# A two-layer attention, HGRN and mixture-of-experts encoder: a shorter router, other early loads, and a gather by sixteen products of 32 columns

## The chip, the cores and the metric

The kernel runs on one core of one Trainium2 chip. A core has TensorE (PE in the rows; its weight loads are listed apart, as PEld), VectorE (DVE), ScalarE (ACT), GpSimd (POOL) and SyncE (SP), which here issues nearly all transfers. The metric is the device time of one execution in microseconds; lower is better. Everything is computed in float32, and each float32 product of the program appears in the trace as two weight loads and two matmuls.

## The reference, cut to what matters

```python
DEPTH, D_MODEL, SEQ = 2, 1024, 256
N_EXPERTS, TOP_K, D_EXPERT = 32, 2, 512            # 4 groups of 8 experts

def _hier_moe(xf, w_rg, b_rg, w_re, b_re, w_gate, w_up, w_down):
    p_g = softmax(xf @ w_rg + b_rg); p_top, g_top = lax.top_k(p_g, 1)
    logits_e = ...                                  # the 8 logits of the chosen group
    w_top, e_top = lax.top_k(jax.nn.softmax(logits_e, axis=-1), TOP_K)
    w_top = w_top / jnp.sum(w_top, axis=-1, keepdims=True)
    weights = p_top * w_top
    ...
    # for every expert e and its tokens hb:
    #     (silu(hb @ w_gate[e]) * (hb @ w_up[e])) @ w_down[e], scaled and summed

def reference(x, ...):
    for l in range(DEPTH):
        h = _rmsnorm(x, attn_norm_g[l])
        x = x + _mixer(h, ...)          # window attention and HGRN, gated, then w_out
        h = _rmsnorm(x, ffn_norm_g[l])
        x = x + _hier_moe(h, ...)
    return _rmsnorm(x, final_norm_g)
```

## The kernel before, in words

Each of the two layers has a mixer and an expert stage. The order of the work on every engine is written out by hand, and the engines meet through counting semaphores (`inc` and `wait`). SP issues the weight loads in one fixed order; each waits until its place is free, and a load that waits holds up those behind it.

**The mixer** is 21 units of products with `w_in` (lines 554 to 582), window attention in four groups (`scores`, `sink_max`, `probs`, `prob_turn`, `pv`), the HGRN part in eight steps, and then `up_attn`, `up_hgrn`, `merge` and `mix_out`, which multiplies by `w_out` and writes token tile 0 and two halves of token tile 1. `x`, with 128 tokens to a tile, takes the sums (`mixed`).

**The router** (`mix_and_route`) turns the new `x` (`turn_mixed`, `turned_mixed`), multiplies it by the router's weights (`logits`), computes one over the root of the mean square (`squares_mixed`, `root`, `inverse_root`), and for each token tile picks the group and the two best experts (`route`, 14 VectorE instructions up to `mask_in`). `places` sums the masks, so that each token gets a number in its expert, and `select` makes from that number a matrix `sel` of 128 tokens by 32 slots. The three matmuls of `stay_warm` (line 749) compute nothing that is used.

**An expert** (lines 872 to 907 on TensorE) has 32 slots. `gather` (line 768) multiplies `sel` by `x`: for each token tile four products, each with 32 columns of weights and 256 moving columns, which write four groups of 32 output partitions side by side. The weights of an expert are loaded so that partition p holds features 8p to 8p+7, so `gather` reads `x` as `"p (f c) -> p c f"`: neighbours in the moving operand lie eight floats apart. ScalarE copies the result (`rows_out`), TensorE turns it (`rows_turn`, line 777), and VectorE scales it into `hs` (`tokens_in`, line 1782). `gate_up` multiplies `hs` by the gate and up weights, ScalarE and VectorE make the hidden values (`gate_out`, `hidden`), TensorE turns them (`hid_turn`, which reads every second float), and `down` multiplies by the down weights. `sel_turn` and `add_up` bring the result of the expert before back to its tokens. TensorE's order in expert e is: `gate_up` of e, `sel_turn` of e, `add_up` of e-1, `gather` of e+1, `hid_turn` of e, `rows_turn` of e+1, `down` of e.

**The loads of the experts**: gate, up and down weights are 2 MB each, 6 MB for an expert, 32 experts to a layer. The first three experts and a part of the fourth are loaded during the mixer. Then SP follows the list of lines 464 to 467: `(4, 0, ("gu_mm", 1))` reads "gate weights of expert 4, once one `gate_up` is done". The places of gate and up of expert 7 are those of expert 5, so their loads wait for six `gate_up`. From expert 8 on a loop issues the loads of expert e behind `gate_up` and `down` of expert e-2.

Of the kernel before, what the change touches and what calls it, by code (L numbers as in the profile page):

```python
# [56 lines left out]
OVER_E = 28  # L57
LOOP_E = 6
# [56 lines left out]
def constants():  # L115
# [23 lines left out]
    put("falling", np.arange(NE, 0, -1)[None])  # L139
# [4 lines left out]
def layers_program(nc, t):  # L144

    ctx = ExitStack()
    with ctx:
# [78 lines left out]
        hrow = qd[:, :, :].rearrange("p h s -> p (h s)")[:, 0:256]  # L226
# [37 lines left out]
        gexp = cut(hvf, 680, NT, GROUPS)  # L264
        grid = cut(ogf, 0, MAX_OVER, NE)
# [5 lines left out]
        ss, rs0, rstd, rs1, rs2, ssh = sm(0), sm(2), sm(4), sm(6), sm(28), sm(30)  # L271
# [20 lines left out]
        SPREAD_B = OB[0][:, 0:S]  # L292
        LB = UB
# [14 lines left out]
        for n, per in (("raw_turned", 4), ("spread_mm", 1), ("turned", 4), ("unit_mm", UNITS), ("qk_turned", 3), ("score_mm", 4), ("prob_turned", 4),  # L308
                       ("pv_mm", 4), ("kend_turned", 2), ("state_mm", 2), ("at_mm", 8), ("at_turned", 8), ("o_mm", 8),
                       ("y_turned", 2), ("ua_mm", 4), ("uh_mm", 4), ("wout0_mm", 2), ("wout_mm", WO_PARTS), ("logit_mm", 2), ("pos_mm", 2), ("count_mm", 1),  # L310
                       ("gather_mm", NE), ("rows_turned", NE), ("gu_mm", NE), ("hid_turned", NE), ("down_mm", NE),
# [3 lines left out]
                       ("unit_seen", UNITS), ("sigmoid", 16), ("squares", 4), ("prob_exp", 4), ("f_log", 4), ("kend_exp", 1),  # L315
                       ("kendT_in", 2), ("state_in", 2), ("ek_exp", 16), ("qc_exp", 2), ("osq", 2), ("prob_out", 4), ("at_out", 8),
                       ("e2exp", 2), ("rows_in", NE), ("gu_seen", NE), ("hidT_in", NE), ("y_in", NE), ("selT_in", NE),

                       ("raw_in", 3), ("raw_last", 1), ("rstd_in", 1), ("diag_in", 1), ("norm_in", 2), ("xn_in", 2), ("yn_in", 2), ("fin_in", 2), ("h_in", 4), ("roped_in", 1), ("qkT_in", 3), ("sunk", 4), ("prob_in", 4),
                       ("ya_in", 4), ("unit_done", 4), ("f_in", 4), ("b_in", 4), ("kend_in", 1), ("ek_in", 16),  # L320
                       ("qe_sub", 2), ("qe_in", 2), ("at_in", 8), ("y_ready", 2), ("yT_in", 2),
                       ("merged_in", 4), ("x_mixed", 3), ("x_done", 4), ("e2sub", 2), ("mask_in", 2), ("wr_in", 1), ("sel_first", 1),
                       ("route_in", 1), ("sel_in", NE), ("hs_in", NE), ("hid_in", NE), ("selw_in", NE),
                       ("mean_in", 5), ("root_log", 5), ("root", 5),
# [7 lines left out]
                                                "hidT", "rows", "rows_turned", "selw", "sel_turned", "selT", "down", "y", "sum", "sp_past", "act_past", "dve_past")}  # L332
# [35 lines left out]
        def _(sp):  # L368
# [19 lines left out]
            def wait_used(l, n):  # L388
# [6 lines left out]
                elif n < W_IN_LOADS:  # L395
                    wait(sp, "unit_mm", l, min(2 * n + 2, UNITS))
                elif n == W_IN_LOADS:
                    wait(sp, "ua_mm", l, 4)
                elif n == W_IN_LOADS + 1:
                    wait(sp, "uh_mm", l, 4)  # L400
                else:
                    wait(sp, "wout_mm", l, n - W_IN_LOADS - 1)
# [17 lines left out]
            for l in range(DEPTH):  # L420
# [92 lines left out]
        def _(pe):  # L513
# [5 lines left out]
            def turn_mixed(l, parts):  # L519


                for g in parts:
                    tt, q = g // 2, g % 2
                    if g != 1:
                        wait(pe, "x_mixed", l, (1, 1, 2, 3)[g])
                    if g >= 2:
                        wait(pe, "h_in", l, g - 1)
                    for c in range(4):
                        m = pe.transpose(TB[q][:, P * c:P * c + P], x[:, tt, P * (4 * q + c):P * (4 * q + c) + P], ident)
                    inc(m, "turned")  # L530
# [162 lines left out]
            def up_attn(l, i):  # L693
# [6 lines left out]
                for a in range(2):  # L700
# [4 lines left out]
                inc(m, "ua_mm")  # L705
# [13 lines left out]
            def mix_out(l, tt, halves, chunks=range(KC)):  # L719

                for c in chunks:
# [11 lines left out]
                    if (tt, half) == (1, 1) and c % 4 == 3:  # L733
                        inc(m, "wout_mm")
                    if (tt, half) != (1, 1) and c == KC - 1:
                        inc(m, "wout0_mm")

            def logits(l, tt, chunks=range(KC)):
                for c in chunks:
                    if c % 4 == 0:  # L740
                        wait(pe, "h_in", l, 2 * tt + c // 4 + 1)
# [7 lines left out]
            def stay_warm(l):  # L749

                wait(pe, "x_mixed", l, 3)
                for _ in range(3):
                    pe.matmul(OB[1][:, :], ident, const[:, 0:512], start=True, stop=True)
# [14 lines left out]
            def gather(b, tiles=range(NT)):  # L768

                for tt in tiles:  # L770
                    for q in range(4):
                        m = pe.matmul(part(GB, 0)[32 * q:32 * q + 32, :], sel[:, b, tt, :],  # L772
                                      x[:, tt, :].rearrange("p (f c) -> p c f", c=KC)[:, 2 * q:2 * q + 2, :],
                                      start=(tt == 0), stop=(tt == NT - 1))
                return m

            def rows_turn():

                for half in range(2):
                    m = pe.transpose(part(GB, 1)[:, P * half:P * half + P], hrow[:, P * half:P * half + P], ident)  # L780
                return m
# [60 lines left out]
            def overflow(l):  # L842
# [3 lines left out]
                with pe.If(over > 0):  # L846
                    wait(pe, "selT_in", l, OVER_E + 1)
                    with pe.Fori(0, MAX_OVER) as j:
                        with pe.If(j < over):
                            pe.wait_ge(ov["sel"], j + 1)  # L850
                            gather(1).then_inc(ov["gather"], 1)
                            pe.wait_ge(ov["rows"], j + 1)
                            rows_turn().then_inc(ov["rows_turned"], 1)
# [1167 lines left out]
```

## Time and profile before

| | us |
|---|---|
| median of 3 runs | 1395.8 (1393.84 to 1395.89) |
| the profiled execution | 1391.4 |
| its span, first to last instruction | 1389.6 |
| TensorE busy | 1177.1 |
| VectorE busy | 517.1 |
| ScalarE busy | 350.4 |
| granted TensorE clock, mean share of full | 0.962 |

The chain of waits follows the execution back from its last instruction. It puts 52% of the span on TensorE and 36% on transfers, which are almost all loads of up weights into the buffers that the rows call `late`. The program's names in the rows are those of buffers: `score` is the PSUM bank of the gather and of gate and up, `qT` holds `hs`, `ft` holds `sel` and the hidden values, `yaT` the gate and the weighted `sel`, `turn` two banks for turned values and for `down`.

### The profile page before, as it was taken

The numbers are of one execution on the slowest core, as the hardware profiler recorded it, in microseconds if no ns is written. First come the engines' busy times: TensorE is split into PE (matmuls) and PEld (weight loads), VectorE is DVE, ScalarE is ACT, GpSimd is POOL, SyncE is SP. The second block draws the span as 40 slices with busy tenths as digits, with TensorE's granted clock in tenths as the row PEclk, the third lists the DMA queues.
The fourth block names the chain that finished last, engine by engine and source line by source line (L and its number), as shares of the span: only waits on it lengthen the run. The fifth ranks groups of instructions, "written<-read, shape, count | busy, mean of one in ns | idle before, by whom it ended". The sixth has DMA issues, their size and how long they took to land.

```text
span 1389.6 us, 27173 instructions
## 1 busy us (share of the span) xinstructions
PE 1177.1 (85%) x11398; PEld 740.2 (53%) x11398; DVE 517.1 (37%) x1187; ACT 350.4 (25%) x996; POOL 4.0 (0%) x10
## 2 busy tenths in 40 slices
PE   8999999899777777777799999998986776777785
PEld 7788886444333333334487888854443433333343
DVE  3554443553232322322345535335433232232323
ACT  2437630122111111111124467101211111111112
POOL 0000000000000000000000000000000000000000
PEclk9999999999999999999999999999999999899998
DMA  9923364799999999999994233558999999999996
GB/s 338 324 92 122 122 242 182 308 399 420 428 430 425 429 429 429 425 430 426 415 393 146 93 137 126 225 227 344 416 427 428 428 429 427 428 428 429 427 426 259
DMA packets 69029, 467.62 MB, mean 337 GB/s; under 512 B 15145, under 2 KB 19425, under 8 KB 44130
## 3 DMA queue, kind: packets, MB, share of 16 engines
q1 hardware_dynamic: 68370, 465.61, 82.0%
q8 instruction: 50, 0.82, 0.2%
q10 hardware_dynamic: 592, 1.06, 0.2%
q14 instruction: 17, 0.14, 0.0%
HBM read 465.60 MB, written 1.05 MB: 336 GB/s over the span
## 4 chain that ended last, share of the span: by engine, by line
PE 52%; DMA 36%; DVE 6%; issue 3%; ACT 2%; SPq 1%; ACTq 0%; DVEq 0%
DMA late<-in_w_expert_up 33%; PE score L788 14%; PE unit L580 13%; PE unit L577 7%; PE turn L810 3%; DMA ring<-in_w_expert_up 3%; DVE yaT L1791 3%; PE out L731 2%; PE unit L731 2%; PE score L660 1%; PE score L715 1%; PE unit L703 1%; PE turn L703 1%; PE out L715 1%; PE turn L802 1%
## 5 line engine op out<-in xcount | busy, mean ns | idle before, releaser
L788 PE MATMUL score<-late,qT 128*32 128x256 f32 x1792 | 138.6, 473 | 81.0 <-DMA late<-in_w_expert_up 71.3
L1790 DVE TENSOR_SCALAR yaT<-yaT 64x256 f32<-64x256 f32 x64 | 18.3, 285 | 503.7 <-ACT qT L1272 503.7
L580 PE MATMUL unit<-wide,ring 128*128 128x256 f32 x896 | 199.0, 380 | 0.0
L580 PEld LDWEIGHTS unit<-wide,ring 128*128 128x128 f32 x896 | 168.2, 190 | 24.8 <-issue 3.0
L788 PE MATMUL score<-ring,qT 128*32 128x256 f32 x2176 | 138.6, 407 | 50.5 <-issue 46.6
L788 PEld LDWEIGHTS score<-late,qT 128*32 128x32 f32 x1792 | 68.6, 131 | 149.4 <-issue 126.3
L788 PEld LDWEIGHTS score<-ring,qT 128*32 128x32 f32 x2176 | 81.2, 113 | 104.4 <-issue 68.1
L772 PE MATMUL score<-x,ft 128*32 128x256 f32 x1024 | 130.1, 636 | 0.8 <-DVE ft L1745 0.3
L1271 ACT ACTIVATE yaT<-score 64x256 f32<-64x256 f32 x64 | 24.2, 378 | 402.3 <-PE score L788 402.3
L1791 DVE RECIPROCAL yaT<-yaT 64x256 f32<-64x256 f32 x64 | 111.7, 1745 | 2.2
L577 PE MATMUL unit<-ring,wide 128*128 128x256 f32 x448 | 98.8, 380 | 0.8 <-DMA ring<-in_w_in 0.8
L577 PEld LDWEIGHTS unit<-ring,wide 128*128 128x128 f32 x448 | 84.3, 190 | 12.9 <-DMA ring<-in_w_in 1.0
L810 PE MATMUL turn<-ring,ft 128*32 128x256 f32 x1088 | 66.7, 382 | 9.2 <-ACT ft L1281 5.0
L802 PEld LDWEIGHTS turn<-const,ft 128*128 128x128 f32 x128 | 20.1, 207 | 100.2 <-issue 100.2
L823 PE MATMUL unit<-junk,at_sb 32*128 32x256 f32 x512 | 72.5, 400 | 1.0 <-ACT junk L1327 1.0
L823 PE MATMUL out<-junk,at_sb 32*128 32x256 f32 x512 | 72.5, 400 | 0.0
L802 PE MATMUL turn<-const,ft 128*128 128x128 f32 x128 | 30.5, 320 | 41.1 <-DVE ft L1793 41.0
L810 PE MATMUL turn<-gate,ft 128*32 128x256 f32 x960 | 58.0, 382 | 5.7 <-ACT ft L1281 5.0
L772 PEld LDWEIGHTS score<-x,ft 128*32 128x32 f32 x1024 | 29.0, 118 | 60.3 <-issue 59.7
L1278 ACT ACTIVATE qd<-score 128x256 f32<-128x256 f32 x64 | 24.6, 384 | 139.2 <-PE score L772 139.2
L1302 ACT ACTIVATE junk<-turn 128x256 f32<-128x256 f32 x60 | 23.0, 384 | 128.2 <-PE turn L810 128.2
L810 PEld LDWEIGHTS turn<-ring,ft 128*32 128x32 f32 x1088 | 32.9, 109 | 34.7 <-issue 12.9
(262 smaller groups left out, 1314.8 us busy)
## 6 DMA issues: line engine op xcount, KB each, us to landing
ring<-in_w_expert_gate SPq DMA_DIRECT2D x34, 2048.0 KB, 18.8
ring<-in_w_expert_up SPq DMA_DIRECT2D x34, 2048.0 KB, 23.2
ring<-in_w_expert_down SPq DMA_DIRECT2D x34, 2048.0 KB, 21.5
late<-in_w_expert_gate SPq DMA_DIRECT2D x28, 2048.0 KB, 18.5
late<-in_w_expert_up SPq DMA_DIRECT2D x28, 2048.0 KB, 23.0
gate<-in_w_expert_down SPq DMA_DIRECT2D x28, 2048.0 KB, 23.4
ring<-in_w_in SPq DMA_DIRECT2D x19, 2048.0 KB, 17.9
ring<-in_w_out SPq DMA_DIRECT2D x4, 2048.0 KB, 8.0
```

What stands on the lines that cost most here:

```text
L577: m = pe.matmul(b[:, 256 * a:256 * a + 256], h[:, c, P * a:P * a + P], w[:, c, c0:c0 + 256], start=(c == 0), stop=(c == KC - 1))
L580: m = pe.matmul(b[:, 256 * a:256 * a + 256], w[:, c, c0 + P * a:c0 + P * a + P], h[:, c, :], start=(c == 0), stop=(c == KC - 1))
L703: m = pe.matmul(UA[i][:, 256 * a:256 * a + 256], w[:, c, f:f + P], yaT[:, c, :], start=(c == 0), stop=(c == 3))
L715: m = pe.matmul(UH[i][:, 256 * a:256 * a + 256], w[:, c, f:f + P], yhT[:, c, :], start=(c == 0), stop=(c == 3))
L731: m = pe.matmul(ACC[tt][half][:, :], merged[:, c, P * tt:P * tt + P], w[:, c % 4, 512 * half:512 * half + 512], start=(c == 0), stop=(c == ...
L772: m = pe.matmul(part(GB, 0)[32 * q:32 * q + 32, :], sel[:, b, tt, :], x[:, tt, :].rearrange("p (f c) -> p c f", c=KC)[:, 2 * q:2 * q + 2, ...
L788: m = pe.matmul(part(HB, b)[32 * q:32 * q + 32, :], hs[:, b, c % 2, c // 2, :], (wg, wu)[q // 2][:, c, :].rearrange("p (m j) -> p m j", j= ...
L802: m = pe.transpose(HT_B[:, P * j:P * j + P], hid[:, b, j::2], ident)
L810: m = pe.matmul(part(YB, b)[32 * q:32 * q + 32, :], hidT[:, b, j, 32 * half:32 * half + 32], wd[:, half, j, 256 * q:256 * q + 256], start= ...
L823: return pe.matmul(part(SUMS[q], tt), selT[32 * q:32 * q + 32, b, tt, :], ysb[32 * q:32 * q + 32, b, :], start=start, stop=True, skip_grou ...
L1278: return A(hrow, part(GB, 0), ACT.Copy)
L1791: own(V.reciprocal(g, g))
```

## The change

**Loads.** In the list of SP, gate and up of expert 5 move ahead of down of expert 4, and gate and up of expert 6 ahead of down of expert 5.

**Gather.** The operands trade places: for each token tile eight products, each with 128 columns of `x` as weights (every eighth float) and the 32 columns of `sel` moving. The result is turned already, so the copy on ScalarE and the two turns on TensorE go, for each of the 32 experts, and `tokens_in` waits for `gather_mm`.

**Router.** `route` has 11 instructions up to `mask_in` in place of 14: an instruction that returns the eight largest values replaces maxima and masks. `inverse_root` has two VectorE steps behind the root in place of four, and `root` on ScalarE reads the sums itself. The second half of token tile 1 is split in two quarters. `gather` of tile 0 for expert 0 comes right behind the logits, and `stay_warm` is two matmuls of 256 columns in place of three of 512.

**Mixer.** `sink_max` of group 0 goes ahead of `silu_unit` 4 on VectorE; `outputs` 7 goes between the two halves of `up_attn` 1.

```diff
 SP:
                 for e, k, used in ((3, 1, ("logit_mm", NT)), (4, 0, ("gu_mm", 1)), (4, 1, ("gu_mm", 1)), (3, 2, ("down_mm", 1)),
-                                   (4, 2, ("down_mm", 2)), (5, 0, ("gu_mm", 2)), (5, 1, ("gu_mm", 2)), (5, 2, ("down_mm", 3)),
-                                   (6, 0, ("gu_mm", 3)), (6, 1, ("gu_mm", 3)), (6, 2, ("down_mm", 4)),
+                                   (5, 0, ("gu_mm", 2)), (5, 1, ("gu_mm", 2)), (4, 2, ("down_mm", 2)), (6, 0, ("gu_mm", 3)),
+                                   (6, 1, ("gu_mm", 3)), (5, 2, ("down_mm", 3)), (6, 2, ("down_mm", 4)),
                                    (7, 0, ("gu_mm", 6)), (7, 1, ("gu_mm", 6)), (7, 2, ("down_mm", 6))):
 PE:
-                up_attn(l, 1)
+                up_attn(l, 1, range(1))
                 outputs(l, 7)
+                up_attn(l, 1, range(1, 2))
                 up_attn(l, 2)
                 y_turn(l, 1)
...
                 logits(l, 0)
-                mix_out(l, 1, (1,), range(4))
-                turn_mixed(l, (2,))
-                mix_out(l, 1, (1,), range(4, 6))
+                mix_quarters(l, (2, 3), range(4))
+                turn_mixed(l, 2)
+                mix_quarters(l, (2,), range(4, 6))
                 places(l, 0)
-                mix_out(l, 1, (1,), range(6, KC))
+                mix_quarters(l, (2,), range(6, KC))
+                mix_quarters(l, (3,), range(4, 6))
                 logits(l, 1, range(4))
-                turn_mixed(l, (3,))
-                logits(l, 1, range(4, KC))
-                stay_warm(l)
+                turn_mixed(l, 3)
+                mix_quarters(l, (3,), range(6, KC))
+                logits(l, 1, range(4, 6))
+                turn_mixed(l, 4)
+                logits(l, 1, range(6, KC))
                 wait(pe, "sel_first", l, 1)
                 gather(0, range(1))
+                stay_warm(256)
                 places(l, 1)
                 wait(pe, "sel_in", l, 1)
                 inc(gather(0, range(1, NT)), "gather_mm")
-                wait(pe, "rows_in", l, 1)
-                inc(rows_turn(), "rows_turned")
+                stay_warm(256)
...
             def gather(b, tiles=range(NT)):
                 for tt in tiles:
-                    for q in range(4):
-                        m = pe.matmul(part(GB, 0)[32 * q:32 * q + 32, :], sel[:, b, tt, :],
-                                      x[:, tt, :].rearrange("p (f c) -> p c f", c=KC)[:, 2 * q:2 * q + 2, :],
-                                      start=(tt == 0), stop=(tt == NT - 1))
+                    xs = x[:, tt, :].rearrange("p (f c) -> p c f", c=KC)
+                    for c in range(KC):
+                        at = P * (c % 2) + SLOTS * (c // 2)
+                        m = pe.matmul(part(GB, 1)[:, at:at + SLOTS], xs[:, c, :], sel[:, b, tt, :],
+                                      start=(tt == 0 and c == 0), stop=(tt == NT - 1), skip_group_check=True)
                 return m
...
 PE, expert:
                 wait(pe, "sel_in", l, e + 2)
-                if not first:
-                    wait(pe, "hs_in", l, e)
                 inc(gather(1 - b), "gather_mm")
                 wait(pe, "selT_in", l, e + 1)
                 wait(pe, "hid_in", l, e + 1)
                 inc(hid_turn(b), "hid_turned")
-                wait(pe, "rows_in", l, e + 2)
-                inc(rows_turn(), "rows_turned")
 ACT, expert:
-                wait(act, "gather_mm", l, e + 2)
-                inc(rows_out(), "rows_in")
 DVE, expert:
                 if not last:
-                    wait(dve, "rows_turned", l, e + 2)
+                    wait(dve, "gather_mm", l, e + 2)
 DVE, route:
-                link(V.tensor_reduce(t1, mt, AX_X, ALU.max))
-                tv, c = last_tie(tt, mt, t1, NE)
-                link(V.tensor_scalar(one_m1, tv, c, None, ALU.is_equal))
-                link(V.scalar_tensor_tensor(out=mt, in0=one_m1, scalar=NEG, in1=mt, op0=ALU.mult, op1=ALU.add))
-                link(V.tensor_reduce(t2, mt, AX_X, ALU.max))
-                tv, c = last_tie(tt, mt, t2, NE)
-                inc(V.scalar_tensor_tensor(out=one_m, in0=tv, scalar=c, in1=one_m1, op0=ALU.is_equal, op1=ALU.add), "mask_in")
+                link(V.max(best[:, tt, :], mt))
+                link(V.scalar_tensor_tensor(out=key, in0=mt, scalar=t2, in1=C("falling"), op0=ALU.is_ge, op1=ALU.mult))
+                link(V.scalar_tensor_tensor(out=key, in0=mt, scalar=t2, in1=key, op0=ALU.is_gt, op1=ALU.add))
+                link(V.max(keys[:, tt, :], key))
+                inc(V.tensor_scalar(one_m, key, keys[:, tt, 1:2], None, ALU.is_ge), "mask_in")
 DVE, layer:
                 silu_unit(l, 3)
+                sink_max(l, 0)
                 silu_unit(l, 4)
-                sink_max(l, 0)
                 prob_in(l, 0)
```

## Rows read from the trace of the kernel before

**Rows 1.** The page: busy share of TensorE, and bytes moved in 40 equal slices.
```profile
PE 1177.1 (85%) x11398; PEld 740.2 (53%) x11398; DVE 517.1 (37%) x1187; ACT 350.4 (25%) x996; POOL 4.0 (0%) x10
GB/s 338 324 92 122 122 242 182 308 399 420 428 430 425 429 429 429 425 430 426 415 393 146 93 137 126 225 227 344 416 427 428 428 429 427 428 428 429 427 426 259
```

**Rows 2.** The chain that ended last, in order of time: start us, us, what.
```profile
303.90 3.67 PE score L788 x64
308.78 1.76 DVE yaT L1791
312.42 1.93 PE turn L810 x32
314.35 3.67 PE score L788 x64
...
351.05 24.54 DMA late<-in_w_expert_up
```

**Rows 3.** SP's queue, loads of experts 3 to 7: start us, us, engine, line.
```profile
272.69 10.70 SPq L462 DMA_DIRECT2D ring<-in_w_expert_down  x2
283.44 0.43 SPq L462 DMA_DIRECT2D ring<-in_w_expert_gate  x1
...
318.03 0.33 SPq L462 DMA_DIRECT2D ring<-in_w_expert_gate  x1
```

**Rows 4.** Stretches of 4 us: busy time and count of each engine, clock, DMA share, GB/s.
```profile
264.00:268.00 4.00, 4.00 (x54) 1.58 (x43) 1.22 (x2) 1.15 (x3) 0.00 (x0) 1.00 0.40 70
280.00:284.00 4.00, 3.62 (x60) 2.25 (x64) 2.92 (x9) 0.77 (x3) 0.00 (x0) 1.00 0.61 262
316.00:320.00 4.00, 4.00 (x62) 2.14 (x58) 1.13 (x2) 1.14 (x3) 0.00 (x0) 1.00 1.04 381
```

**Rows 5.** Timeline of expert 3, layer 0: start us, us, instruction, count, idle before.
```profile
293.31 0.40 PE L788 MATMUL score<-ahead,qT 128*32 128x256 f32 x2
...
297.10 0.44 PE L796 MATMUL turn<-const,yaT 128*128 128x128 f32 x2
...
298.54 2.03 PE L772 MATMUL score<-x,ft 128*32 128x256 f32 x16
...
301.12 0.48 PE L802 MATMUL turn<-const,ft 128*128 128x128 f32 x2 [0.55 <-DVE ft L1793]
...
301.96 1.93 PE L810 MATMUL turn<-ring,ft 128*32 128x256 f32 x32
...
303.71 0.64 PE L788 MATMUL score<-ring,qT 128*32 128x256 f32 x8
```

**Rows 6.** Timeline of the router: eight logit products in layer 0.
```profile
239.84 1.87 PE L744 MATMUL unit<-wr,wide 128*128 128x36 f32 x16
```

**Rows 7.** Groups by line and shape: weight loads of two turns, and additions of x.
```profile
L802 PEld LDWEIGHTS turn<-const,ft 128*128 128x128 f32 x128 | 20.1, 207 | 100.2 <-issue 100.2
L796 PEld LDWEIGHTS turn<-const,yaT 128*128 128x128 f32 x128 | 12.9, 141 | 28.6 <-issue 26.9 <-DVE yaT L1757 1.7
L829 PE MATMUL unit<-x,const 128*128 128x256 f32 x16 | 4.5, 405 | 0.0
```

**Rows 8.** Timeline of a turn's weight loads, in the loop: start us, us, instruction, count.
```profile
1185.81 0.20 PEld L796 LDWEIGHTS turn<-const,yaT 128*128 128x128 f32 x2 [0.43 <-issue]
```

**Rows 9.** Timeline from the last logits to gate and up of expert 0, layer 0.
```profile
253.19 0.26 DVE L1692 SCALAR_TENSOR_TENSOR hv<-unit,small,bias 128x36 f32<-128x36 f32 x1 [0.52 <-PE unit L744]
...
256.58 0.25 DVE L1705 SCALAR_TENSOR_TENSOR hv<-hv,small 128x32 f32<-128x32 f32 x1
...
258.28 0.41 PE L764 MATMUL score<-hv,const 128*128 128x32 f32 x2
...
259.31 1.10 PE L772 MATMUL score<-x,ft 128*32 128x256 f32 x8 [0.17 <-DVE ft L1745]
...
261.47 0.42 DVE L1783 TENSOR_TENSOR qT<-score,gains 128x256 f32<-128x256 f32 x1 [0.81 <-PE score L780]
...
262.04 3.85 PE L788 MATMUL score<-ring,qT 128*32 128x256 f32 x64 [0.68 <-DVE qT L1783]
```

**Rows 10.** Waits: engine, line, waited for, us in total, times, longest.
```profile
PE turn L617 <- DVE gate L1578: 2.3, 2, 1.2
```

**Rows 11.** Timeline of gate and up of expert 31, layer 0, and the next layer's start.
```profile
680.87 3.85 PE L788 MATMUL score<-ring,qT 128*32 128x256 f32 x64 [1.25 <-DMA ring<-in_w_expert_up]
...
694.50 1.25 PE L542 MATMUL turn<-const,x 128*128 128x128 f32 x8 [0.74 <-DVE x L1957]
```

More of the change, by code:

```diff
@@ L331, in layers_program @@
         OV = [{n: sem(f"over_{n}{l}") for n in ("landed", "sel", "gather", "hs", "gu", "seen", "hid", "turned",
-                                                "hidT", "rows", "rows_turned", "selw", "sel_turned", "selT", "down", "y", "sum", "sp_past", "act_past", "dve_past")}
+                                                "hidT", "selw", "sel_turned", "selT", "down", "y", "sum", "sp_past", "act_past", "dve_past")}
               for l in range(DEPTH)]
@@ L517, in arrived, with turn_mixed @@
                 pe.wait_ge(landed[s], 16 * (loads_before(l, s) + n // RING + 1))
[L519 to L530, printed above, removed]
+            def turn_mixed(l, g):
+                tt, c0, c1 = MIXED[g]
+                if g != 1:
+                    wait(pe, "x_mixed", l, (1, 1, 2, 3, 4)[g])
+                if g >= 2:
+                    wait(pe, "h_in", l, g - 1)
+                for c in range(c0, c1):
+                    m = pe.transpose(TB[g % 2][:, P * (c - c0):P * (c - c0) + P], x[:, tt, P * c:P * c + P], ident)
+                inc(m, "turned")
             def turn_raw(l):
@@ L691, in y_turn, with up_attn @@
                 inc(m, "y_turned")
-            def up_attn(l, i):
+            def up_attn(l, i, halves=range(2)):
                 if i == 0:
@@ L699, in up_attn @@
                 w = slot3(slot_of(l, W_IN_LOADS), 4, D)
-                for a in range(2):
+                for a in halves:
                     f = P * (2 * i + a)
@@ L732, in mix_out, with mix_quarters @@
                                       w[:, c % 4, 512 * half:512 * half + 512], start=(c == 0), stop=(c == KC - 1))
-                    if (tt, half) == (1, 1) and c % 4 == 3:
+                    if c == KC - 1:
+                        inc(m, "wout0_mm")
+            def mix_quarters(l, quarters, chunks):
+                for c in chunks:
+                    w = slot3(slot_of(l, W_IN_LOADS + 2 + c // 4), 4, D)
+                    for q in quarters:
+                        m = pe.matmul(LAST_Q[q - 2], merged[:, c, P:2 * P], w[:, c % 4, 256 * q:256 * q + 256],
+                                      start=(c == 0), stop=(c == KC - 1))
+                    if c in (3, KC - 1):
                         inc(m, "wout_mm")
-                    if (tt, half) != (1, 1) and c == KC - 1:
-                        inc(m, "wout0_mm")
             def logits(l, tt, chunks=range(KC)):
                 for c in chunks:
-                    if c % 4 == 0:
-                        wait(pe, "h_in", l, 2 * tt + c // 4 + 1)
+                    if (tt, c) in TURN_AT:
+                        wait(pe, "h_in", l, TURN_AT.index((tt, c)) + 1)
                     if tt == 0 and c == 0:
@@ L747, in logits, with stay_warm @@
                         inc(m, "logit_mm")
[L749 to L753, printed above, removed]
+            def stay_warm(n):
+                pe.matmul(OB[1][:, 0:n], ident, const[:, 0:n], start=True, stop=True)
             def places(l, tt):
@@ L1275, in selT_out @@
                 return A(selT[:, b, :, :], ST_B.rearrange("p (t s) -> p t s", t=NT), ACT.Copy)
-            def rows_out():
-                return A(hrow, part(GB, 0), ACT.Copy)
             def hidT_out(b):
@@ L1336, in overflow @@
                         with act.If(j < over):
-                            act.wait_ge(ov["gather"], j + 1)
-                            rows_out().then_inc(ov["rows"], 1)
                             act.wait_ge(ov["gu"], j + 1)
@@ L1497, in mix_and_route @@
                 weights(l, 0)
-                wait(dve, "wout_mm", l, WO_PARTS)
-                mixed(l, 1, (1,), 3)
+                mixed_quarter(l, 2)
                 turned_mixed(l, 3)
+                mixed_quarter(l, 3)
+                wait(dve, "squares", l, 4)
+                inc(V.scalar_tensor_tensor(out=rs0[:, 0:1], in0=ssh[:, 1:2], scalar=1.0 / D, in1=rs0[:, 0:1], op0=ALU.mult,
+                                           op1=ALU.add), "mean_in")
+                turned_mixed(l, 4)
+                wait(dve, "mean_in", l, 1)
                 inverse_root(l, 5, 1, 2, D)
```

118 lines of the change are left out of this document (61 added, 57 removed).

## The prediction

> **What bounds the kernel now.** I read the page first: TensorE is busy for 85% of the span, which says nothing yet, since the slices of the transfer rate fall into two kinds [rows 1]. In the expert stages the queue moves 425 to 430 GB/s, slice after slice; in the mixers it moves 92 to 244, because places come free late. So the question for each stage is what ends its waits. The chain in order of time answers it [rows 2]: for the first experts of a layer it runs through TensorE, ScalarE and VectorE, one `gate_up` every 10.4 us (314.35 - 303.90), and from about 329 us on through up weights, waits of some 24 us each. An expert's 6.29 MB at 428 GB/s take 14.7 us, so behind the first experts TensorE has 4.3 us of slack per expert and the transfers set the pace. A layer thus ends when the queue has moved its last bytes, and what can be won or lost is (a) when the queue is without work and (b) whether TensorE stays under 14.7 us.
>
> For (a): the queue is short at 264 to 268 us (70 GB/s), at 280 to 284 (262) and at 316 to 320 (381) [rows 4]. The last counts most: gate weights of expert 7 leave at 318.03 [rows 3], when `gate_up` of expert 5 is done (314.35 + 3.67 = 318.02 [rows 2]), just as the queue runs dry. From there on all remaining loads follow without a gap. So **the end of a layer hangs on the moment at which expert 5 has its gate and up products**, and bytes that arrive earlier only wait.
>
> **TensorE's period, before.** From the timeline of expert 3 [rows 5]: `gate_up` to `sel_turn` 3.79 (297.10 - 293.31), `sel_turn` and `add_up` 1.44 (to 298.54), `gather` 2.03 and a wait of 0.55 for the hidden values, `hid_turn` to `down` 0.84 (301.12 to 301.96), `down` to the next `gate_up` 1.75 (to 303.71). That is 10.40. Without gather and wait 7.82 us stay. If the new gather takes G, the period is 7.82 + G as soon as G is over 2.58.
>
> **The price of the new gather** is the unknown of this change. It has 16 products, so 32 weight loads of 128 columns with 32 columns moving behind each; the loads set its pace. No row shows a weight load whose elements lie eight floats apart. Bounds:
> - Nearest in shape are the logits: 16 loads of 128 contiguous columns with 36 moving take 1.87 us, 0.117 each [rows 6]. G would be 3.74.
> - Nearest in the data read is the old gather itself, which streams the same `x` with the same step of eight floats. Its 16 matmuls run four side by side, so four rounds take 2.03 us [rows 5], 0.51 for 256 elements. `gate_up` has 16 such rounds in 3.67 us [rows 2], 0.23 for 256 elements, and its elements lie in pairs 16 bytes apart. So both cost about the same for each separate 16-byte place: 1.98 ns (0.51 / 256) and 1.79 ns (0.23 / 128). 128 columns in 128 places would be 0.23 to 0.25 per load.
> - That a step costs a weight load too is shown by `hid_turn`, which reads every second float: 207 ns for a load against 141 for the same turn of contiguous values [rows 7].
> - From below: contiguous loads of a turn follow each other faster than those of the logits: two in 0.20 [rows 8] at 0.141 each [rows 7], so 0.06 apart. Were the new loads like these, G would be 1.9 and hidden.
>
> I take **0.23**, by the old gather and `gate_up`, since the operand and its step are the same and `hid_turn` shows that weight loads are not exempt: G = 32 x 0.23 = 7.4, and the period is **15.2 us, above the 14.7 of the transfers**. The ends 0.06 and 0.25 stay for rivals and range.
>
> The Trainium skill, page "SBUF — State Buffer", section "Specifications (TRN2)", says that a read needs at least two hits in each 16-byte line for full bandwidth and pays for every crossing to a new line. By it `x` at 32 bytes, one hit per line, pays, as the pace of the old gather agrees; for a weight load of that step no run here shows it yet. The skill's page "TensorE: Matmul & The Clock Gate", section "LDWEIGHTS (loading the stationary operand)", goes by the column count alone, columns over 1.2 in ns; by it a load would take an estimated 107 ns whatever the step, and the sum would be that of the first rival below.
>
> **The rest, part by part.**
> - *Copy and turns removed.* Worth nothing by themselves: `rows_turn` stood between `hid_turn` and `down`, where TensorE waits for ScalarE's copy anyway (the 0.84 above), and the copy on ScalarE ran beside the gather. If that cover were gone they would be worth 0.4 us an expert.
> - *Mixer.* TensorE waits 1.2 us per layer for the first probabilities [rows 10]; `sink_max` ahead of `silu_unit` 4 moves that chain ahead by more than this: -1.2. What is queued behind it, `silu_unit` 4, only feeds unit 6, later. Moving `outputs` 7 gives 0, since `y_turn` still stands behind `up_attn` 2.
> - *Router up to the logits.* The last quarter halves the steps of sum, turn and copy, and waits for half of the logits (half of 1.87 [rows 6]) and a short turn placed ahead of it. I take 0, with 1 us to either side.
> - *Route.* 14 instructions from 253.19 to 256.83 (256.58 + 0.25) [rows 9], 0.26 each; three fewer give -0.8. With cheap loads, `places` then starts at 256.0 in place of 258.28, as gather of tile 0 (1.9) and a short `stay_warm` are done by then: -2.3. At 0.23, gather of tile 0 takes 3.7 from 253.1, `stay_warm` 0.4, and `places` starts at 257.2: -1.1.
> - *Places to `gate_up` 0.* 3.76 us before (258.28 to 262.04 [rows 9]). After: 1.03 to the second gather, the gather, 0.25 to its end, 0.57 for `tokens_in`: 3.7 with cheap loads (0), 5.55 at 0.23 (+1.8).
> - *Loads reordered.* Gate and up of expert 5 no longer stand behind down of expert 4 on SP's queue (the second issue of the first row of rows 3, at about 283.1, then 283.44), which fills the hole at 280 to 284. It wins nothing, since expert 7 waits for `gate_up` of expert 5 all the same; down of expert 4, now behind, is read at 312.42 only [rows 2].
>
> So `gate_up` of expert 0 starts 0.5 us earlier per layer at 0.23 (-1.2 - 1.1 + 1.8), and 3.5 earlier with cheap loads.
>
> **The sum.** From `gate_up` of expert 0 to that of expert 31 layer 0 takes 418.8 us now (262.04 [rows 9] to 680.87 [rows 11]). At 15.2 per expert TensorE never waits for a transfer: expert 0, without `add_up`, 14.1; experts 1 to 29, 29 x 15.2 = 440.8; expert 30 up to `gate_up` 31, 13.3 (3.79 + 1.44 + 7.4 + 0.7); the additions of `x` 4.5 per layer (4.5 is half of them in both layers [rows 7]). That is 472.7, so +53.9, less 0.5: +53.4. Behind `gate_up` 31 nothing changes (13.6 us to the next layer [rows 11]). Both layers: +107. The profiled execution took 1391.4, 1.8 more than its span of 1389.6, so 1498; the median of the runs lies 4.4 above that execution, so I forecast **1503 us**. Each 0.01 us on a load is 0.32 per expert and 20 us in all, so this case's own range is 1475 to 1530.
>
> **Rivals.**
> 1. *A strided load costs what a contiguous one costs* (0.117). Then G is 3.74 and the period 11.6, below 14.7, so the transfers still set the pace, but `gate_up` of expert 5 comes 4 x 1.16 = 4.6 later against 3.5 won in front: +1.1 per layer, +2 in all: 1398, within 1392 to 1404. For it: the logits' pace. Against: `hid_turn`.
> 2. *The loads pass for less than 0.08 each*, in the manner of the contiguous turns, so that gather stays in the shadow of the hidden values (G under 2.58). Then the period stays 10.4 and the router's gain reaches expert 5 whole: 3.5, and about 0.9 more from the 16 shorter loads of the second gather; -4.4 per layer, 1387. This is the other side, **faster**. Against it: no 128-column load of a plain product goes under 0.117.
> 3. *A price between*, about 0.165: period 13.1, expert 5 10.8 later, some 2.5 won: +8 per layer, 1412, with 1404 to 1460 for 0.13 to 0.21. TensorE takes over from the transfers for the whole layer at a period of some 13.3, since the first experts are loaded ahead.
>
> **How the numbers follow.** Forecast 0.68; rival 1 0.13; rival 2 0.12; rival 3 0.07. A measurement here can tell about 0.2%, 2.8 us. Faster: rival 2 and a little of rival 1, 0.15. Same: most of rival 1, 0.09. Slower: 0.76. To leave out no more than 2 in 10 the range must reach from rival 1 to the upper end of the forecast's own range: 1390 to 1530; rival 2 and the tail above are left out.
>
> **What would show it.** Weight loads of `x` with 128 columns that follow each other at 0.23, a gather of over 7 us, a `gate_up` every 15.2 us in the loop, a rate of some 414 GB/s in the expert stages (6.29 MB in 15.2 us) with no wait for up weights, and a chain that is TensorE's. Right for the small steps: no wait for the first probabilities, `mask_in` 11 instructions behind the logits, gate and up of expert 5 issued right at `gate_up` of expert 1. Wrong: waits for up weights of over 20 us still in the chain.

## The result and the profile after

The changed kernel takes 1631.2 us (median, 1629.6 to 1632.6) where the kernel before takes 1395.9 us: a ratio of 1.168, 95% interval 1.166 to 1.170. The forecast was 1503, its range ended at 1530. The direction was right, the loss is more than twice the forecast one (235 us in place of 107).

The page of the changed kernel, engines and slices (columns as on the page before):

```profile
span 1629.2 us, 28861 instructions
...
PE 1575.4 (97%) x12322; PEld 1201.0 (74%) x12322; DVE 512.9 (31%) x1161; ACT 326.8 (20%) x936; POOL 4.0 (0%) x10
...
PEclk9999997878778788787899999978878788787777
...
L784 PEld LDWEIGHTS score<-ft,x 128*128 128x128 f32 x2048 | 492.3, 334 | 24.8 <-issue 24.8
```

TensorE is now busy for 97% of the span, and the granted clock, 0.9 and more in nearly all slices of the mixers, stands mostly at 0.7 to 0.8 in those of the experts. `gather` is line 784, `gate_up` 793, `sel_turn` 801, `hid_turn` 807, `down` 815, `add_up` 828. The chain of waits in order of time (start us, us, what), from expert 3 on:

```profile
320.62 7.75 PE score L784 x32
329.22 3.37 PE turn L815 x32
332.59 3.63 PE score L793 x61
337.67 7.75 PE score L784 x32
```

Between the experts it is TensorE's; no transfer stands in it there any more. One period, in the timeline (start us, us, instruction, count, idle before), answers to [rows 5]:

```profile
320.56 7.82 PE L784 MATMUL score<-ft,x 128*128 128x32 f32 x32
328.19 0.67 PE L807 MATMUL turn<-const,ft 128*128 128x128 f32 x2
329.22 3.37 PE L815 MATMUL turn<-ring,ft 128*32 128x256 f32 x32 [0.37 <-ACT ft L1283]
...
336.15 0.44 PE L801 MATMUL turn<-const,yaT 128*128 128x128 f32 x2
...
337.60 0.66 PE L784 MATMUL score<-ft,x 128*128 128x32 f32 x2
```

A period is 17.04 us here (337.60 - 320.56) and 17.07 in the middle of the loop, against 15.2 forecast. The gather takes its share as foreseen (7.63 until `hid_turn`, forecast 7.4). What was not foreseen stands in the next rows: `down` takes 3.20 us to the next `gate_up` (332.42 in the same timeline) where it took 1.75, and `hid_turn` to `down` 1.03 where it took 0.84. The windows of that period (stretch, its length, busy time and count of PE, PEld, DVE, ACT, POOL, granted clock, DMA share, GB/s) tell why:

```profile
320.56:328.20 7.64, 7.64 (x37) 7.64 (x33) 2.39 (x3) 0.00 (x0) 0.00 (x0) 0.81 0.25 103
328.20:329.20 1.00, 0.66 (x3) 0.26 (x3) 0.64 (x2) 0.28 (x1) 0.00 (x0) 0.50 0.00 0
329.20:332.40 3.20, 3.18 (x32) 1.50 (x36) 0.81 (x4) 0.00 (x0) 0.00 (x0) 0.53 0.00 0
332.40:336.10 3.70, 3.70 (x68) 1.88 (x60) 0.00 (x0) 0.39 (x1) 0.00 (x0) 1.00 0.69 195
336.10:337.60 1.50, 1.50 (x23) 0.93 (x19) 0.39 (x2) 1.15 (x3) 0.00 (x0) 1.00 1.02 426
```

The clock is 2.4 GHz at the start of the gather and 1.2 GHz at its end (mean 0.81), stays there through `hid_turn` and nearly all of `down` (0.50, 0.53), and is back for `gate_up` (1.00). The rate in the expert stage is 6.29 MB in 17.07 us, 368 GB/s, and the queue stands idle for parts of each period.

Where the span's 239.6 us came from (1629.2 - 1389.6), by starts in the two timelines: from `gate_up` of expert 0 to that of expert 31, 534.5 in place of 418.8 in layer 0 and 536.2 in place of 418.9 in layer 1, together +232.9; from a layer's first product to `gate_up` 0, +0.6 and +2.1; behind `gate_up` 31, +1.0 and +2.5; the first product of the program itself came 0.7 later.

### The profile page after: what moved, and what is told of

Same layout as the page of the kernel before. It is cut to its first block, busy times and chain, and to the rows that moved or that the text cites. A ratio compares the mean times of both kernels' runs of the same rounds, so it can differ in the third digit from the quotient of the medians.

```text
span 1629.2 us, 28861 instructions
## 1 busy us (share of the span) xinstructions
PE 1575.4 (97%) x12322; PEld 1201.0 (74%) x12322; DVE 512.9 (31%) x1161; ACT 326.8 (20%) x936; POOL 4.0 (0%) x10
## 4 chain that ended last, share of the span: by engine, by line
PE 95%; ACT 2%; DVE 1%; issue 1%; DMA 1%; SPq 0%; DVEq 0%
PE score L784 30%; PE score L793 15%; PE turn L815 12%; PE unit L584 11%; PE unit L581 6%; PE unit L828 4%; PE turn L807 2%; PE unit L736 2%; PE turn L801 1%; ACT ft L1283 1%; PE score L664 1%; PE score L720 1%; PE unit L707 1%; PE turn L707 1%; PE out L720 1%
## 5 line engine op out<-in xcount | busy, mean ns | idle before, releaser
L784 PEld LDWEIGHTS score<-ft,x 128*128 128x128 f32 x2048 | 492.3, 334 | 24.8 <-issue 24.8
L784 PE MATMUL score<-ft,x 128*128 128x32 f32 x2048 | 500.9, 412 | 4.7 <-issue 4.6
L1790 DVE TENSOR_TENSOR qT<-score,gains 128x256 f32<-128x256 f32 x64 | 27.2, 425 | 339.8 <-PE score L784 339.8
L1283 ACT ACTIVATE ft<-turn 128x128 f32<-128x128 f32 x64 | 17.8, 278 | 528.3 <-PE turn L807 528.3
L815 PE MATMUL turn<-ring,ft 128*32 128x256 f32 x1088 | 109.8, 576 | 13.1 <-ACT ft L1283 13.1
L815 PE MATMUL turn<-gate,ft 128*32 128x256 f32 x960 | 96.6, 575 | 11.6 <-ACT ft L1283 11.6
L793 PE MATMUL score<-late,qT 128*32 128x256 f32 x1792 | 107.6, 390 | 0.0
L815 PEld LDWEIGHTS turn<-ring,ft 128*32 128x32 f32 x1088 | 46.9, 164 | 71.2 <-issue 63.2
L581 PEld LDWEIGHTS unit<-ring,wide 128*128 128x128 f32 x448 | 84.3, 190 | 12.8 <-DMA ring<-in_w_in 1.0
L793 PEld LDWEIGHTS score<-late,qT 128*32 128x32 f32 x1792 | 56.7, 109 | 46.4 <-issue 1.3
L815 PEld LDWEIGHTS turn<-gate,ft 128*32 128x32 f32 x960 | 41.6, 164 | 63.1 <-issue 58.3
```

Source lines behind the costliest of these rows:

```text
L581: m = pe.matmul(b[:, 256 * a:256 * a + 256], h[:, c, P * a:P * a + P], w[:, c, c0:c0 + 256], start=(c == 0), stop=(c == KC - 1))
L784: m = pe.matmul(part(GB, 1)[:, at:at + SLOTS], xs[:, c, :], sel[:, b, tt, :], start=(tt == 0 and c == 0), stop=(tt == NT - 1), skip_group_ ...
L793: m = pe.matmul(part(HB, b)[32 * q:32 * q + 32, :], hs[:, b, c % 2, c // 2, :], (wg, wu)[q // 2][:, c, :].rearrange("p (m j) -> p m j", j= ...
L815: m = pe.matmul(part(YB, b)[32 * q:32 * q + 32, :], hidT[:, b, j, 32 * half:32 * half + 32], wd[:, half, j, 256 * q:256 * q + 256], start= ...
L1283: return A(hidT[:, b, :, :], HT_B.rearrange("p (j s) -> p j s", j=2)[:, :, 0:64], ACT.Copy)
```

## The experiments

Four questions: is the loss the gather's; is its price that of the step; is the clock a term of its own, and what takes it down; and what are the small parts worth.

**The gather taken out, and the gather alone.** The first kernel is the changed one with `rows_out`, `rows_turn` and the old `gather` put back; the second is the kernel before with only the new gather in place of gather, copy and turns (the main lines of that edit):

```
-for q in range(4):
-    m = pe.matmul(part(GB, 0)[32 * q:32 * q + 32, :], sel[:, b, tt, :], x[:, tt, :]...[:, 2 * q:2 * q + 2, :], ...)
+for c in range(KC):
+    m = pe.matmul(part(GB, 1)[:, at:at + SLOTS], xs[:, c, :], sel[:, b, tt, :], ...)
```

> The changed kernel with the old gather, its copy and its turns put back; the order of the loads, the mixer's two moves and the router's shorter chain stay as changed. Theory A (the whole loss is the new gather's): expert 5 gets its gate and up products about 2 us sooner per layer, and the period of TensorE is 10.4 us again, so the time is 1389 to 1394 us. Rival B (one of the small parts loses something too): 1398 us or more. Theory A also expects no stretch of the first experts at the half clock.

> The kernel before with nothing but the new gather in place of gather, copy and turns. Theory A (the loss is the gather's alone): 1629 to 1640 us, period 17.1 us, gather 7.8 us, down 3.3 us at the half clock. Rival B (part of the loss comes from the small parts, or from the two together): under 1620 us.

Measured: 1393.3 us, ratio 0.9986 (0.9967 to 1.0004), period 10.4 in the first experts; and 1641.2 us, ratio 1.175 (1.173 to 1.177), period 17.07, gather 7.82, `down` 3.3. The loss is the gather's, whole; the second kernel is 1 us over its bound, so the other parts together save some 10 us beside the new gather, 6 of them ahead of `gate_up` 0 (it starts 255.3 and 256.7 us after the layer's first product there, 253.1 and 252.7 in the changed kernel).

**The price of the step.** Each product's 128 columns of `x` were taken contiguously, and, in another kernel, at several steps:

```
-xs = x[:, tt, :].rearrange("p (f c) -> p c f", c=KC)
+xs = x[:, tt, :].rearrange("p (c f) -> p c f", c=KC)
...
-m = pe.matmul(..., xs[:, c, :], sel[:, b, tt, :], ...)
+st = ((1, 2, 3, 4), (8, 8, 4, 2))[tt][c // 2]
+m = pe.matmul(..., x[:, tt, 0:P * st:st], sel[:, b, tt, :], ...)
```

> The changed kernel, its sixteen products per expert loading 128 contiguous columns of x in place of every eighth one, so that other columns are gathered than the reference's; count of instructions and all waits as before it. Theory A (the load's price is the step's: one 16-byte place per element): loads follow each other at about 0.12 us, the gather takes 3.7 to 3.9 us, the period is 11.6 us where the clock stays at 2.4 GHz and up to 13.5 us where it falls as in the changed kernel (hid_turn and down 1.7 us longer); the transfers set the pace again: 1392 to 1420 us. Rival B (price of 128 columns and 32 moving ones whatever the step): the gather stays at 7.8 us and the time at 1631 us.

> The changed kernel, the loads of the gather read x at other steps, so that other columns are gathered than the reference's: in the first tile two products each at a step of 1, 2, 3 and 4 floats, in the second four at 8, two at 4 and two at 2. Theory A (each separate 16-byte place costs 1.9 ns, and 128 columns never take under 0.117 us): 0.117 us per load at step 1, 0.12 to 0.13 at step 2 (64 places), 0.18 at step 3 (96 places), 0.24 at steps 4 and 8 (128 places). Rival B (any step but 1 costs alike): 0.24 at steps 2, 3, 4 and 8. Rival C (the price grows with the distance): step 8 is dearer than step 4.

Weight loads in the timeline of the second kernel, from one gather, at steps of 1, 2, 3, 4 and then 8 and 4 floats, one row for each step (start us, us, instruction, count). That kernel's time, 1580.4 us in a single run, mixes the steps.

```profile
283.48 0.52 PEld L786 LDWEIGHTS score<-ft,x 128*128 128x128 f32 x4 [0.33 <-issue]
283.92 0.55 PEld L786 LDWEIGHTS score<-ft,x 128*128 128x128 f32 x4
284.39 0.77 PEld L786 LDWEIGHTS score<-ft,x 128*128 128x128 f32 x4
285.07 1.02 PEld L786 LDWEIGHTS score<-ft,x 128*128 128x128 f32 x4
285.99 2.00 PEld L786 LDWEIGHTS score<-ft,x 128*128 128x128 f32 x8
287.90 1.03 PEld L786 LDWEIGHTS score<-ft,x 128*128 128x128 f32 x4
```

From start to start, divided by the count: 0.110 us a load at step 1, 0.118 at step 2, 0.170 at step 3, 0.230 at step 4, 0.239 at step 8. Theory A holds in each: 96 places cost 1.8 ns each, 128 places 1.8 to 1.9, and 64 places hide behind the pace of a contiguous load. At these steps the count of 16-byte places sets the price; from 4 to 8 floats, twice the step with the same count, it grows by only 0.009 us. The Trainium skill, page "SBUF — State Buffer", section "Specifications (TRN2)", says that 16-byte lines need at least two hits each for full bandwidth: these rows show it for weight loads too, two hits at 0.118 against one at 0.230 and more. The Trainium skill, page "TensorE: Matmul & The Clock Gate", section "LDWEIGHTS (loading the stationary operand)", goes by columns alone, an estimated 107 ns at any step; the rows are near it at steps 1 and 2 and refute it from step 3 on.

The first kernel missed its range: 1434.6 us, ratio 1.027 (1.025 to 1.029). Its gather is as expected, 3.76, but two of three experts still run slowly:

```profile
303.92 3.76 PE L784 MATMUL score<-ft,x 128*128 128x32 f32 x32
...
308.34 3.56 PE L815 MATMUL turn<-ring,ft 128*32 128x256 f32 x32 [0.37 <-ACT ft L1283]
316.99 3.76 PE L784 MATMUL score<-ft,x 128*128 128x32 f32 x32
...
321.41 3.19 PE L815 MATMUL turn<-ring,ft 128*32 128x256 f32 x32 [0.37 <-ACT ft L1283]
330.00 3.76 PE L784 MATMUL score<-ft,x 128*128 128x32 f32 x32
...
334.43 1.93 PE L815 MATMUL turn<-gate,ft 128*32 128x256 f32 x32 [0.37 <-ACT ft L1283]
```

So a gather of half the length also takes the clock down, in most experts (`down` 3.56, 3.19, 1.93, and so on). Why every third one keeps it stays open. The period is 12.5 us in the mean of the first experts, and in layer 0 the first gather behind the loop took 9.85 us, a stall to which the last experiments come back. By starts, its span is 43.2 us longer than the one before; 21.5 of them lie between `gate_up` 0 and 5 and 16.8 between `gate_up` 28 and 31 (both layers), and for these last experts the expectation had no term.

**The clock.** Same loads, but each product moves 128 columns in place of 32:

```
-m = pe.matmul(part(GB, 1)[:, at:at + SLOTS], xs[:, c, :], sel[:, b, tt, :], ...)
+m = pe.matmul(part(GB, 1)[:, P * (c % 2):P * (c % 2) + P]..., xs[:, c, :],
+              sel[:, b, tt, :].unsqueeze(1).broadcast_to([P, 4, SLOTS]), ...)
```

> The changed kernel, each product of the gather moving 128 columns in place of 32 (the selection four times over, four products added into the same columns, so the gathered rows are not the reference's). The loads of x and their step stay. Theory A (TensorE has so little to move behind each slow load that the clock is lowered during the gather, and hid_turn and down then run at 1.2 GHz): the loads still follow at 0.24 us, the granted clock stays at 1.0 through the whole period, down takes 1.93 us again, the period is 15.4 us and the time 1520 to 1535 us. Rival B (the slow loads themselves, not the little that moves, lower the clock, or down is slow for another reason): down stays at 3.3 us and the time at 1625 to 1640 us.

Measured: 1526.9 us, ratio 1.093 (1.091 to 1.095). The clock in the slices of its page:

```profile
PEclk9999999999999999999999999999999999999988
```

One `down` of its timeline:

```profile
305.54 1.93 PE L817 MATMUL turn<-gate,ft 128*32 128x256 f32 x32 [0.37 <-ACT ft L1285]
```

The gather takes 7.91, the loads keep their pace, the clock stays up, `down` is back at 1.93, the period is 15.52. Four times the columns make the kernel 104 us faster (1631.2 - 1526.9). The loss of 235 us is thus 104 for the clock and 131 for what is left with the clock held; some 128 of these go with the step of the loads, as the next kernel shows (1526.9 - 1398.9). The Trainium skill, page "TensorE: Matmul & The Clock Gate", section "Part 1: The HAM clock gate (the "warmup" mystery)", calls the low clock the default that activity lifts; this pair agrees (0.50 and 0.53 in `hid_turn` and `down` with 32 columns moving behind each load, 1.00 with 128), and it shows that an engine that the profile gives as busy without a gap can still lose its clock.

> The changed kernel with both: the sixteen products load contiguous columns of x and move 128 columns each (so the gathered rows are not the reference's). Theory A (the loss is made of two terms, the step's price and the clock, and each is gone): gather 3.8 to 4 us, clock 1.0 in the first experts, down 1.93 us, period 11.4 to 11.6 us, below the 14.7 us of the transfers, so that expert 5 gets its products some 4 us later per layer than with the old gather: 1396 to 1410 us. Rival B (there is a third term): over 1415 us.

With both, contiguous loads and 128 columns: gather 3.84, `down` 1.93, period 11.4, 1398.9 us, ratio 1.0026 (1.0008 to 1.0044). No third term of their size is left.

**The small parts.** The kernel before with one part alone: the list of early loads, and the router (of whose edits only that of the fillers is shown).

```
-(4, 2, ("down_mm", 2)), (5, 0, ("gu_mm", 2)), (5, 1, ("gu_mm", 2)), ...
+(5, 0, ("gu_mm", 2)), (5, 1, ("gu_mm", 2)), (4, 2, ("down_mm", 2)), ...
```

```
-stay_warm(l)
 wait(pe, "sel_first", l, 1)
 gather(0, range(1))
+stay_warm(256)
 places(l, 1)
```

> The kernel before with nothing but the reordered early loads. Theory A (a layer's end hangs on the moment at which expert 5 has its products, bytes that come earlier only wait): the short stretch near 280 to 284 us is filled, the queue is short later instead, while expert 7 waits for its place, and the time stays within 3 us of before. Rival B (a filled hole is won time): the 1.5 us of the hole in each layer are won, 1392 to 1394 us where before has 1396.

> The kernel before with nothing but the router's shorter chain (last part of the mixer in quarters, shorter norm chain and route, two short fillers on TensorE in place of three long ones) and the old gather. Theory A: gate and up of expert 0 start 1.3 to 2 us sooner per layer than before, counted from the layer's first product, and so does the end of layer 0; the time is 2 to 4 us under that of before, if the end of layer 1 is not stopped by TensorE's wait for its instructions behind the loop (up to 5 us in the run with the old gather). Rival B (what is won in front is waited away at a transfer): gate and up of expert 31 at the same time after the layer's first product as before.

The loads alone: 1389.8 against 1394.2 us, ratio 0.9963 (0.9946 to 0.9980). This is faster, and by the medians more than the 3 us that Theory A allowed, though the interval (2.8 to 7.5 us) just reaches them. The chain of waits at expert 8, layers 0 and 1 (start us, us, what). The kernel before:

```profile
329.03 17.18 DMA late<-in_w_expert_up
...
1014.65 18.56 DMA late<-in_w_expert_up
```

With the loads alone:

```profile
327.55 17.29 DMA late<-in_w_expert_up
...
1013.61 17.09 DMA late<-in_w_expert_up
```

A window of layer 0 with the loads alone (columns as above), which answers to the last of [rows 4]:

```profile
316.00:320.00 4.00, 3.89 (x46) 1.38 (x34) 2.55 (x4) 1.18 (x4) 0.00 (x0) 1.00 0.71 205
```

With the hole at 280 to 284 filled, the queue is short here instead, as foreseen: 205 GB/s, before 381. The natural guess is that before it still holds a rest of earlier bytes when the weights of expert 7 leave, and that without it expert 8's up weights land sooner. The rows do not show this. In layer 1 these weights land 1.5 us sooner after their issue, and `gate_up` 5 to 8 takes 32.4 in place of 33.9; in layer 0, where the short queue is seen, they land no sooner, and the way takes the same (32.5 and 32.4). The longer wait also occurs with the new order: 18.26 in layer 0 of the kernel with the longer filler below, whose way takes 33.5. From `gate_up` 0 to 31 the profiled execution is 1.0 and 0.8 us shorter than that of before, where the medians differ by 4.5. The spread differs too, 1388.5 to 1392.3 us in 9 runs against 1390.0 to 1401.2 in 26. Where the gain arises is open.

The router alone is no gain: 1399.3 us, ratio 1.0027 (1.0004 to 1.0049), with 1392.7 to 1405.5. Its profile is of one of the fastest executions, 1393.1 us, and so doesn't show what the slower ones lose. In it `gate_up` 0 starts 2.0 and 1.2 us sooner after the layer's first product (250.5 and 249.4, before 252.6 and 250.6), but in layer 0 the way from `gate_up` 0 to 5 takes 55.8 us, 3.7 more than before. No transfer is waited for there. Windows of layer 0 of that kernel:

```profile
260.00:262.00 2.00, 2.00 (x20) 1.10 (x24) 0.79 (x4) 0.00 (x0) 0.00 (x0) 0.50 0.96 414
...
272.00:274.00 2.00, 2.00 (x24) 1.00 (x20) 0.00 (x0) 0.10 (x1) 0.00 (x0) 0.50 1.02 434
```

It is the clock again, down at `gate_up` and `down` of expert 0 (5.93 and 3.15 us in the chain), behind a router that has shorter fillers. In layer 1 of the same execution, behind the same fillers, it stays up: `gate_up` 0 takes 3.86 and `down` 1.93. So two more kernels: one with the loads and the mixer's two moves on the old router (`sink_max(l, 0)` ahead of `silu_unit(l, 4)`, `outputs` 7 inside `up_attn` 1), one with all small parts and the old gather, and a longer filler:

```
 gather(0, range(1))
-stay_warm(256)
+stay_warm(512)
+stay_warm(512)
```

> The kernel before with the reordered early loads and the mixer's two moves (the first maximum ahead of its unit, the last outputs in the middle of an upward product); router and gather as before. Theory A: the mixer is 0.8 us shorter per layer (as in the run with the old gather, against the run with the router alone), and the expert stage passes this on: 1.6 us under the run with the loads alone, ratio to before 0.994 to 0.997, and runs that lie as close together as there. Rival B (what the mixer wins is waited away at the first expert): same as the loads alone, 0.996 to 0.999.

> The run with the old gather once more, with the first short filler of the router four times as long (two products of 512 columns in place of one of 256). Theory A (the shorter chain leaves TensorE idle between the gather and places, its clock falls to 1.2 GHz there, and where it hasn't risen by gate and up of expert 0 these and down run slowly): the granted clock stays at 1.0 from the logits on in both layers, gate and up of expert 0 start 248.3 to 249 us after the layer's first product and take 3.85 us; 1385 to 1391 us, unless TensorE's wait for its instructions behind the loop takes it back. Rival B (the clock has nothing to do with it): a spread of 10 us from run to run as without the filler, and 1392 to 1395 us.

With the longer filler the clock holds in layer 0. Its partner with the short filler is the first experiment, the old gather put back, and there it doesn't. One window of each, the short filler first:

```profile
258.00:260.00 2.00, 1.32 (x8) 0.69 (x10) 0.83 (x3) 0.00 (x0) 0.00 (x0) 0.50 0.99 426
```

```profile
258.00:260.00 2.00, 1.32 (x23) 0.84 (x26) 1.35 (x5) 0.00 (x0) 0.00 (x0) 1.00 0.98 418
```

In layer 1 it is the other way round: with the short filler the clock stays up and `down` of expert 0 takes 1.93; with the longer one it falls behind `gate_up` 0, and `down` takes 3.06:

```profile
956.00:958.00 2.00, 2.00 (x28) 1.07 (x24) 0.69 (x4) 0.00 (x0) 0.00 (x0) 0.52 1.07 459
```

With the longer filler `gate_up` 0 starts 249.1 and 248.6 us after the first product, 3.5 and 2.0 sooner than before, and takes 3.8 in both layers; with the short one 250.1 and 248.6, and 4.1 and 3.9. The times are 1391.6 us, ratio 0.9971 (0.9953 to 0.9988), and 1393.3, 0.9986 (0.9967 to 1.0004): the intervals overlap. So the clock's fall at expert 0 is seen and costs what the rows say, but that the filler's length decides it is not shown, and the spread stays (1387.5 to 1400.3). A part of this spread may stand behind the loop. The chain of waits of the first experiment, old gather and short filler, in layer 1:

```profile
1328.60 1.10 PE score L783 x4
1329.70 5.16 issue
1334.86 2.04 PE score L783 x12
```

TensorE stops for 5.2 us inside a gather, for nothing that the profile names. The changed kernel stops at the same expert, for 2.3 us, the kernel with the longer filler for 6.4, the kernel before for 1.4 inside `down` in layer 0. In or just ahead of each stop one packet of the instruction queue crosses the busy weight queue (at 1332.3 us here, the first since 1055.7). That TensorE waits for its code there is likely but wasn't tried, and the tie to the spread isn't shown either: the execution with the stop of 6.4 is the slowest of its kernel, 1400.3 us, but the one with 5.2 is among the fastest of its own, 1391.0.

The loads with the mixer's moves: 1389.9 us, ratio 0.9961 (0.9944 to 0.9978), within 1388.5 to 1391.5. The mixer is 0.8 us shorter per layer than with the loads alone, but that shows no more in the time than the loads alone do: in layer 0 `down` of expert 0 took 3.50 us, the clock once more, here behind the old, long fillers. These two kernels, the loads with or without the mixer's moves, and the one with the longer filler beat the kernel before by their intervals, by 0.3 to 0.4%.

## Why the prediction went wrong, step by step

- **Price of a load: right.** 0.238 us measured, 0.23 taken from the old gather and `gate_up`, bounds 0.06 and 0.25. From its start to `hid_turn` the gather takes 7.63, forecast 7.4; that alone is 0.2 on each period. Of the supports one doesn't hold: `hid_turn`'s 207 ns against 141 was read as the price of a step of two floats, and such a step cost a load next to nothing (0.118 us against 0.110, from start to start).
- **"Without gather and wait 7.82 us stay": this is the step that failed.** It kept the rest of the period at its old length. Counted by starts as in the prediction, it measured 9.41 us (17.04 - 7.63): `down` takes 1.45 more and `hid_turn` 0.19, because both run at 1.2 GHz behind the new gather. This term is 104 us of the time and was nowhere in the sum, in no rival and in no bound. The trace before showed that the clock could be low while TensorE is busy, in windows of the router (columns as above):

```profile
252.00:254.00 2.00, 2.00 (x10) 1.48 (x11) 1.28 (x8) 0.00 (x0) 0.00 (x0) 0.68 0.96 328
254.00:256.00 2.00, 2.00 (x4) 0.90 (x3) 1.72 (x9) 0.00 (x0) 0.00 (x0) 0.50 0.98 406
```

- **TensorE takes over from the transfers:** right, and no wait for up weights is left in the chain.
- **Start of `gate_up` 0:** forecast 0.5 sooner per layer, measured 0.6 and 2.1 later. The 16 loads of a tile took 3.8 as priced (3.7), but the fillers ran at half the clock, 1.0 us for 256 columns' two passes where 0.4 was taken; and `gate_up` 0 itself took 5.7 and 4.8 in place of 3.85.
- **Mixer:** forecast -1.2 per layer, measured -0.8 (the loads with the mixer's moves against the loads alone). The wait of 1.2 is gone [rows 10], one of 0.5 per layer for the second probabilities is new, in the waits of the changed kernel (columns as there):

```profile
PE turn L621 <- DVE gate L1586: 1.0, 2, 0.5
```

- **Route:** 11 instructions from 252.71 to 255.41, 2.7 us in place of 3.6: -0.9, forecast -0.8.
- **Loads reordered "wins nothing":** wrong by 0.37% (0.20 to 0.54). The prediction took the queue to run dry just when expert 7's weights leave, so that nothing could be won there. What was won instead stays open: a rest of 1.5 us still in the queue shows at expert 8 in layer 1 alone, and a wait as long occurs with the new order too.
- **The end of a layer:** `gate_up` 28 to 31 takes 55.6 us in layer 0, by the forecast's terms 48.2 (two periods of 15.2, 4.5 of additions, 13.3). Of the 7.4 more, 4.2 are the clock (51.4 in the kernel with 128 columns, which has the same stop) and 2.2 the stop in the gather. In layer 1 the way takes 59.3 and 54.2.
- **Rival 1's arithmetic** (price 0.117: period 11.6, 1398 us) is met by the kernel with contiguous loads and 128 columns: 11.4 and 1398.9. Without the 128 columns it isn't: 1434.6. So the rival lacked the same term as the forecast.
- **What is left with the clock held:** 1526.9 us measured, 24 above the forecast and inside its own range (1475 to 1530). The period of 15.52 in place of 15.2 makes 19 of it (0.32 on 58 periods).

## What to carry to other kernels

Price a float32 weight load by the 16-byte places that its operand touches, not by its columns alone: 128 columns took 0.11 to 0.12 us at four or two floats per place, and 0.17 to 0.24 at fewer. Then ask of each new stretch on TensorE how much moves behind its loads, and what runs right after it: if the clock falls, the bill comes with the next products, whose code was not touched. The first products behind the router ran at either level, behind short fillers and behind long ones, so read the granted clock there in each layer before crediting a filler with it.

## What was not expected

- A stretch in which TensorE is busy without a gap lost its clock; 128 moving columns in place of 32 kept it, at next to no cost in the loads' pace (7.91 against 7.82 us a gather).
- The pace of the loads does not change with the clock: the starts of a gather's loads lie 0.236 to 0.240 us apart from the second to the last, at 2.4 GHz and at 1.2.
- An order of loads that only fills a hole in the queue went with a smaller spread of the times: 3.8 us in 9 runs and 3.0 in 12 with the mixer's moves, against 11.1 in 26 before. With the shorter router on top, behind short and long fillers, it is 11.7 and 12.8 again.
